# Moving 8 KB weight rows in two 4 KB packets each, in a decoder block on eight cores

### What is the reference?

```python
xn = rms_norm(h, norm1_w)                      # h: (512, 1024)
proj = xn @ w_in + b_in                        # w_in: (1024, 7184)
u, v, q, k, vg, r, g_lr, gate_a, gate_b = split(proj)
ya = chunked_sgu(gelu(u), gelu(v), ...)        # causal mixing in chunks of 128
gk = log_sigmoid(g_lr @ w_gk2 + b_gk) / 16
yb = gla(q, k, vg, gk, r, gla_norm_w)          # gated linear attention, 4 heads
merged = sigmoid(gate_a) * (ya @ w_branch_a) + sigmoid(gate_b) * (yb @ w_branch_b)
h = h + merged @ w_out
xn2 = rms_norm(h, norm2_w)
h = h + (silu(xn2 @ w_ffn_gate) * (xn2 @ w_ffn_up)) @ w_ffn_down   # d_ff 2816
y = rms_norm(h, final_norm_w)
```

### Which lines change?

The transfers of whole 1 MB blocks get a largest contiguous piece of 4 KB, so that a row of 8 KB is moved as two pieces. The transfers of x, of k and of the last block stay as they are, and so do the issues, the waits, the slots and the place of every byte.

```diff
@@ -263,7 +263,7 @@
                     for n, cs in enumerate((slice(0, 2 * HALF), slice(2 * HALF, 3 * HALF), slice(3 * HALF, 4 * HALF))):
                         sp.dma_start(dst[:, cs], wstream[STORED.index((name, i))][:, cs]).then_inc(last_landed[n], 16)
                 else:
-                    sp.dma_start(dst[:, :], wstream[STORED.index((name, i))]).then_inc(landed[slot], 16)
+                    sp.dma_start(dst[:, :], wstream[STORED.index((name, i))], max_dma_last_dim=4 * KB).then_inc(landed[slot], 16)
 
             for n in range(4):
```

### Where does the old version spend its time?

The page is one execution under the profiler, slowest core; times in us unless marked ns, Lnnn a source line. Parts: engine busy times, 40 slices in busy tenths (PEclk is TensorE's granted clock), DMA queues, the critical chain, the costliest instruction groups (busy, mean ns, idle before and its releaser), DMA issues.

```text
span 253.5 us, 3419 instructions; the slowest of 8 cores (250.4 to 253.5 us)
## 1 busy us (share of the span) xinstructions
PE 219.7 (87%) x1502; PEld 136.0 (54%) x1502; DVE 49.8 (20%) x107; ACT 53.3 (21%) x87; POOL 13.9 (5%) x28
## 2 busy tenths in 40 slices
PE   0589999999999999999998959889999966867582
PEld 0583443446567446666886646556666444634351
DVE  0275240548504010602011021020100200000002
ACT  2088100773600325110110130011101010003002
POOL 8300070001000000000000000000000000000000
PEclk9999999999999999999999999999999997999997
DMA  5999999999999999999999999999999999999911
GB/s 88 288 358 324 345 339 335 330 336 344 336 340 333 327 340 337 310 350 333 349 328 346 333 343 317 335 344 340 337 337 330 345 333 345 339 331 344 298 77 41
DMA packets 12343, 79.78 MB, mean 315 GB/s; under 512 B 1503, under 2 KB 1787, under 8 KB 3368
## 3 DMA queue, kind: packets, MB, share of 16 engines
q1 hardware_dynamic: 11832, 78.79, 93.3%
q0 software_dynamic: 352, 0.63, 0.9%
q10 hardware_dynamic: 144, 0.13, 0.1%
HBM read 79.29 MB, written 0.26 MB: 314 GB/s over the span
## 4 chain that ended last, share of the span: by engine, by line
PE 63%; DMA 29%; ACT 2%; issue 1%; DVE 1%; SPq 1%; DVEq 0%; ACTq 0%
PE acc L668 26%; DMA raw<-wstream 25%; PE acc L729 11%; PE acc L832 6%; PE acc L784 5%; DMA xt<-x_t 5%; PE acc L857 3%; PE acc L707 2%; PE acc L771 1%; PE acc L752 1%; PE acc L681 1%; SPq L266 1%; PE acc L722 1%; PE acc L809 1%; PE acc L714 1%
## 5 line engine op out<-in xcount | busy, mean ns | idle before, releaser
L668 PE MATMUL acc<-raw,hw 128*64 128x256 f32 x320 | 36.7, 387 | 3.5 <-DMA raw<-wstream 3.5
L668 PE MATMUL acc<-raw,xn_own 128*64 128x256 f32 x288 | 33.9, 383 | 0.0
L668 PEld LDWEIGHTS acc<-raw,hw 128*64 128x64 f32 x320 | 22.7, 138 | 16.6 <-DMA raw<-wstream 5.5
L729 PE MATMUL acc<-xt,raw 128*128 128x512 f32 x64 | 28.2, 595 | 0.0
L668 PE MATMUL acc<-raw,act_t 128*64 128x256 f32 x160 | 19.5, 385 | 8.4 <-DMA raw<-wstream 8.4
L668 PEld LDWEIGHTS acc<-raw,xn_own 128*64 128x64 f32 x288 | 19.6, 137 | 11.4 <-issue 1.7
L729 PEld LDWEIGHTS acc<-xt,raw 128*128 128x128 f32 x64 | 12.0, 190 | 15.2 <-issue 14.3
L668 PEld LDWEIGHTS acc<-raw,act_t 128*64 128x64 f32 x160 | 11.0, 136 | 16.5 <-DMA raw<-wstream 9.7
L707 PE MATMUL acc<-ident,xt 128*128 128x128 f32 x32 | 7.5, 426 | 9.9 <-DMA ident<-ident_d 8.9
L784 PE MATMUL acc<-raw,xt 128*128 128x512 f32 x32 | 14.3, 594 | 0.0
L832 PE MATMUL acc<-sc_scaled,xr 128*128 128x256 f32 x64 | 14.1, 381 | 0.0
(11 more groups left out here) (201 smaller groups left out, 198.9 us busy)
## 6 DMA issues: line engine op xcount, KB each, us to landing
raw<-wstream SPq DMA_DIRECT2D x70, 1024.0 KB, 25.0
xt<-x_t SPq DMA_DIRECT2D x4, 512.0 KB, 9.6
raw<-kstream SPq DMA_DIRECT2D x4, 512.0 KB, 16.0
raw<-wstream SPq DMA_DIRECT2D x1, 512.0 KB, 31.4
raw<-wstream SPq DMA_DIRECT2D x2, 256.0 KB, 27.7
swt<-sgu_wt POOLq DMA_DIRECT2D x1, 256.0 KB, 10.2
mask_f<-score_mask POOLq DMA_DIRECT2D x1, 128.0 KB, 9.5
out<-y ACTq DMA_DIRECT2D x1, 128.0 KB, 2.6
```

The costliest lines, as they stand in the source:

```text
L668: mm = pe.matmul(dst[h * T:(h + 1) * T, :], lhs(k), w[:, k, h * DV:(h + 1) * DV], start=(first and k == 0), stop=(last and k == 3), skip_g ...
L729: mm = pe.matmul(bank[B_K[hd]], w[:, k, :], xt[:, k, :], start=(k == 0), stop=(k == KD - 1))
```

### How long did it take before?

| what | value |
|---|---|
| time, median of 3 runs | 253.17 us |
| span of the profiled execution | 253.5 us (its slowest core, core 3; the cores take 250.4 to 253.5) |
| TensorE matmul busy | 219.7 us, 87% |
| VectorE, ScalarE, GpSimd busy | 49.8, 53.3 and 13.9 us |
| moved by DMA | 79.78 MB in 12343 packets, 315 GB/s over the span |
| packets of the sync engine's and ScalarE's queue q1 | 11832, 93.3% of 16 engines' span |
| chain that ended last | TensorE 63%, DMA 29% |

### What was expected?

The prediction took the weight stream, about 219 us, as the bound with TensorE close behind; a 3% faster rate made 6.6 us, of which 5 us counted, giving 248.2 us, between 243.5 and 257 us.

### Faster or slower?

New time over old: 1.0168, so slower.

The kernel with the change takes 257.56 us (median of 4 runs, 255.81 to 257.78) against 253.15 us before (4 runs, 252.76 to 253.91): a ratio of 1.0168, with a 95% interval of 1.0128 to 1.0208. It became slower by 4.4 us.

A forecast was written before the change was run, and what follows sets the result against it.

The forecast's parts named there:

- an estimated gain of 3% in rate for 4 KB packets: Weight stream: 4 KB packets move some 3% faster, 6.6 us of 219 us, estimated from k landing at 368 GB/s on core 3.
- the term of minus 5 us: Weight stream: of the 6.6 us gain, 5 us counted, since blocks also wait for slots that TensorE has to free.
- The way to the other side: Weight stream: 10 ns on each of 560 further packets per engine, 5.6 us more, near 258.8 us; slower had chance 0.22.
- The stream sets the end: Seventy weight transfers, about 219 us, set the pace; TensorE is close behind, its largest wait for weights 12.0 us.
- A slower one comes through almost in full: Weight stream: any slowing reaches the kernel's end almost in full, while a faster stream gives back about 12.0 us at most.

### Why was the prediction wrong, and what of it held?

**The cause.** Each packet takes about 8 to 9 ns of a DMA engine's time besides the time for its bytes, and the change cuts every 8 KB row, one packet before, into two packets of 4 KB. The streams without computation show it: with rows of 8 KB sent as one packet, two or four, eight cores moved 340, 333 and 318 GB/s each, and a core alone 422, 410 and 387. The change gives each of the 16 engines 560 more packets (70 transfers of 128 rows, one more packet a row, over 16 engines), and 560 times 8.3 ns are 4.6 us; the kernel became 4.4 us slower, 257.56 us against 253.15 (3.9 us when only executions with like TensorE clocks are compared). With rows in four packets it took 267.46 us, 14.5 us more than the 252.97 us beside it, where 1680 times 8.8 ns make 14.8. Whether these nanoseconds pass inside the engine or in the memory's answer to it, no run tells apart; that the other cores' traffic isn't needed for them, the core alone shows.

**The step that failed.** The forecast was faster, 248.2 us, from an estimated gain of 3% in rate for 4 KB packets, 5 us of it counted; the fixed cost of the further packets stood in the sum at nothing. The gain was read from one stretch of 6 us in which transfers with 4 KB rows were landing, where core 3 moved 368 GB/s against 335 later. The measured rate goes the other way, 2.1% down (332.9 against 340.1 GB/s), so the term of minus 5 us should have been plus 4.6 us. Two readings speak against it. The six microseconds before that stretch carried 4 KB rows too, and core 3 moved only 272 GB/s in them, with its DMA engines as busy (share 0.99); the 12 us together are at 320, below the later rate. This is that row of core 3, from the kernel before (the last two columns are the DMA share and GB/s):

```profile
6.00:12.00 6.00, 3.05 (x15) 3.06 (x16) 0.82 (x5) 0.21 (x1) 1.80 (x6) 1.00 0.99 272
```

And the same transfers, which the change doesn't touch, moved 292 to 376 GB/s from 12 to 18 us before and 295 to 362 after, depending on the core (347 and 338 on average), while the steady rate from 20 to 220 us differs by 2 GB/s at most between cores. A stretch of 6 us behind a start with small transfers can't show an effect of 2%.

**The way to the other side was the true one.** The prediction named as its strongest rival that each packet has a fixed cost of its own, with 10 ns a packet, 5.6 us and a time near 258.8 us; the measured 8.3 to 9.4 ns and 257.56 us are close to it. It had only a chance of 0.22, and the range ended at 257, half a microsecond under the time. The 10 ns came from no row, so that they lie so near is in part luck. But for a stream whose engines are never idle and whose bytes and order stay the same, the prediction named no mechanism by which smaller packets could gain, and it had one by which they lose.

**What held.** The stream sets the end. A slower one comes through almost in full: the streams alone give 4.6 us for the further packets, and 4.4 us arrived, or 3.9 with like clocks. The DMA engines of the slowest core were busy in every stretch from 18 to 245 us of the changed kernel (share 0.99 to 1.01), so TensorE didn't hold the stream up there. How much TensorE could have taken of a faster stream, no run shows.

**What wasn't the cause.** The queue holds fewer transfers of twice the pieces, and the sync engine is held for 2.4 us in the middle issue in place of 0.3. But with whole 8 KB rows and never more than eight transfers in the queue the kernel took 252.76 us, a ratio of 0.9999 to the kernel before. And where the stream ran alone with 4 KB pieces the sync engine was held as long (2.3 us), while seven transfers stood ready all the time and the engines' share was 1.00: the hold goes with the number of pieces, but the engines don't wait for it. The lower TensorE clock of four cores in the profiled execution isn't it either: two executions with clocks of 0.981 to 1.0 took 257.39 and 255.81 us, where the kernel before took 252.7 us on average in nine executions without such cores.

The Trainium skill's page "DMA: Bandwidth & Descriptors", section "Why small descriptors are slow (HBM only)", says that a DMA engine pays about 3 cycles for each packet and moves 32 bytes of descriptor for each operation. The runs here agree that the cost is fixed and goes with the number of packets; with 850 MHz and 32 bytes a cycle, which the page's section "Where 436 GB/s comes from" states, the two make an estimate of 4 cycles or 4.7 ns. The runs show about twice that, 8.3 to 9.4 ns, and the measured figure is the one to reckon with.

### What carries over to other kernels?

Where the DMA engines are busy all the time, count packets as well as bytes: the time is that of the bytes plus some 9 ns for each packet on an engine, and 128 rows over 16 engines make 8 packets each for every piece that the rows are cut into. Going from 8 KB to 4 KB cost 2 to 3% of such a stream and 2 KB cost 6 to 8%, so keep the rows long, up to the 8 KB tried here. And when the size of a packet is in question, a stream without computation that changes it from stage to stage, within one execution, shows what two traces of the kernel leave open: its three stages with 8 KB pieces agreed within 0.3% (339.5 to 340.4 GB/s on eight cores), where two traces of the kernel with 8 KB rows, the second with its queue held to eight transfers, gave 335.6 and 339.

### What did the runs show that was not expected?

- The cost of a packet doesn't hide behind the memory. With eight cores streaming, an engine takes 385 ns for 8 KB where it takes 311 alone, and each further packet still adds 8.3 to 8.8 ns, against 9.1 to 9.4 alone.
- The Trainium skill's page "HBM Reference", section "Specifications (TRN2)", has a core alone at some 425 GB/s and one of two that share a memory at about 358. The runs agree with the first (422 with 8 KB packets) and stay at 340 in the second case, with all eight cores at work.
- How many transfers stand ready in the queue hardly matters: at most 38.1 us or at most 26.8 us from issue to landing gave the same time, 252.97 and 252.76 us.
- TensorE's clock can fall at a small price here. On core 0 it was granted at 1.00 from 120 to 140 us, with TensorE busy for 18.98 of 20 us, and at 0.81 from 160 us on, between its levels of 1.2 and 2.4 GHz; core 4 was as busy (18.98) and was granted 0.91 from 140 to 160 us, but 1.00 from there to 245 us. Matmuls of core 0 with the hidden state took 438 ns where they took 387 in the trace before. Over the whole execution TensorE was busy for 14 us longer on core 0 than on core 4 (231.9 and 217.8 us), but the span was only 2.8 us longer, as most of it went into the waits for weights: 3.2 us on core 0 and 11.8 on core 4. What runs after the last weights has no such wait to hide in: there sixteen matmuls took 2.28 us on core 0 and 1.90 on core 2. Executions in which some cores were granted about 0.92 over the span took 1.1 us longer on average (253.9 against 252.7 us for the kernel before).

Core 0 of the changed kernel as its clock falls (the last three columns are the granted clock, the DMA share and GB/s), and TensorE's waits for weights on core 0 and on core 4 (us in total, times, longest):

```profile
120.00:140.00 20.00, 18.98 (x108) 15.13 (x106) 1.75 (x4) 1.68 (x4) 0.00 (x0) 1.00 1.00 332
140.00:160.00 20.00, 17.21 (x129) 11.03 (x125) 3.09 (x7) 3.22 (x8) 0.00 (x0) 0.89 0.99 319
160.00:180.00 20.00, 18.65 (x138) 11.42 (x140) 1.68 (x5) 1.61 (x5) 0.00 (x0) 0.81 1.00 340
```

```profile
PE acc L668 <- DMA raw<-wstream: 3.2, 4, 1.0
```

```profile
PE acc L668 <- DMA raw<-wstream: 11.8, 11, 1.5
```
